# The tile stage of a hybrid decoder layer in two passes: latents, queries, keys and values first, then gate, convolution and scan

## The chip, the cores and the metric

The kernel runs on one core of a Trainium2 chip. The metric is the time of one execution on the device, in microseconds (us); the median of the runs stands for a kernel. A core has TensorE (PE, with PEld for its weight loads), VectorE (DVE), ScalarE (ACT), GpSimd (POOL) and SyncE (SP, which here only issues DMAs). Each runs its own instruction stream in order; the streams meet at semaphores. SBUF and PSUM are the on-chip memories; TensorE writes to PSUM.

## What is computed

One step of one decoder layer in which a Mamba-2 scan (SSD) and a latent attention run side by side on the same input:

```python
z, xbc, dt_raw, c_q, c_kv, kr_raw = project(hp, attn_norm_g[l], w_in[l])      # RMS norm, then one product
xa = silu(causal_conv(xpad, conv_w, conv_b))                                  # 4 taps over x, B, C
dt = softplus(dt_raw + dt_bias); A = -exp(a_log)
acs = cumsum(dt * A)                                                          # per chunk of 128 rows
scores = einsum(C, B) * exp(acs_i - acs_j, causal) * dt_j                     # y_diag = scores @ x
y = (y_diag + y_off + d_skip * x) * silu(z)                                   # y_off from the carried state
q = rmsnorm(rope(rmsnorm(c_q) @ w_uq)); lat = rmsnorm(c_kv)                   # per head
k, v = split(lat @ w_ukv); k = rmsnorm([k, rope(kr_raw)])
```

1024 prompt rows behind 16 learned meta rows take the scan and a causal attention of 8 heads; 8 sample rows attend each to 4096 cached latents in pages. Then come the output product, and a gated FFN with 2816 hidden columns. All is float32.

## The kernel before

The program is a row of stages with a barrier between them: tile stage (`tiles_block`, to 449 us of the span), attention of the prompt (to about 626), paged attention of the 8 samples (to about 1160, one sample in some 66 us), mixing and FFN. The change rewrites the tile stage and touches nothing else but one constant of the loads for the attention.

The tile stage works on nine tiles of rows: tile 0, the odd one, holds the 16 meta rows and the 8 sample rows, tiles 1 to 8 hold 128 prompt rows each. One loop runs over the tiles, and in it every engine has its own fixed order, written out by hand in the function `iteration` of its block. All products of this loop are plain float32 ones (line 777), each of which the trace shows as two rows. For a tile the loop does:

- the RMS norm of x, its eight turns (line 784, transposes on TensorE), and the products with `w_in`: xbc in turned form (6 blocks of 128 columns), z (512 columns), dt with the q latent (392) and the kv latent with the rope key (288). ACT copies each result from PSUM to SBUF;
- the four taps of the convolution on DVE (lines 650 and 652) for tile t+1, and its gate silu as exp on ACT, then +1, a reciprocal (lines 611, 612) and a product on DVE;
- the steps dt of this tile (exp and Ln on ACT, small operations on DVE), their running sum by a product with the triangular `upper`, and the spread of the sums over columns by a product with `ones` of `ud`, which POOL makes (line 408);
- on POOL further: `cz` (line 400), the skip term `dx` (411), the weighted steps `xw` (415), the decayed mask `seg` (420), rope of q and k (386 to 391), the reciprocal roots (352 and 353, an addition and a power), and the norm of q and of k's rope columns (433, 435);
- the norm of both latents on DVE (677, 678), their turns, the products with `w_uq` and `w_ukv`, squares on ACT (568, 576), sums on DVE (711, 713), the norm of k (726), the turns of q and k, and their stores to memory by SP;
- the outputs of the scan (715 to 723), y's norm (752) and the carried state (735, 739).

ACT loads one table set at the start (line 452), named by the kernel, that has Ln and Exp. Ln and Exp stand also in the samples, once each per sample (lines 1554 and 1556, the rstd of the cached keys). There the products are split ones: each factor is held as a high and a low half in the reduced type fp32r, and a product is three matmuls, high by high, high by low, low by high (line 2062), one row of the trace each. SP issues the loads of q, k and v for the attention, three per tile: for the first `EARLY` = 4 tiles ahead of the last tile's stores, for the others in the attention stage.

```python
        for t in range(loads.EARLY):
            loads.load(sp, t)
        store(8)
```

## Time and profile before

| | us |
|---|---|
| median of three runs (2065.2 to 2068.72) | 2067.61 |
| profiled execution, its span | 2057.1 |
| tile stage, to the last store of its compute | 0 to 449 |
| first product of the attention | 455.40 |
| samples, per sample | some 66 |
| TensorE busy over the span | 1963.1 (95%) |
| VectorE, GpSimd, ScalarE busy | 1199.2, 636.7, 625.1 |

The profile shows one execution, engine by engine. A run's time is the span and some 10 us around it. The views used are the table of windows (busy time of each engine in a stretch, with the clock granted to TensorE, 1.00 being 2.4 GHz), the timeline of one engine (when an instruction starts, how long it lasts, how long the engine stood before it and what released it), and the groups of instructions by line and shape. Timeline rows of TensorE overlap: the distance between two starts is the pace, not the length of one.

### The profile page before, as it was taken

The page shows a single profiled execution, that of the slowest core. Times are in us where ns is not written, and L with a number is a line of the kernel's source. Part 1 is how long each engine was busy: PE and PEld are TensorE (multiplying, and loading weights), DVE is VectorE, ACT ScalarE, POOL GpSimd, SP SyncE. Part 2 cuts the span into 40 slices and gives each one's busy share as a digit, 9 for nine tenths or more (in the row PEclk, how much of TensorE's full clock was granted, in tenths as well). Part 3 has the DMA queues.
Part 4 walks back from the last instruction along what each step waited for, and adds up shares of the span by engine and source line. Part 5 has one row for each costly group of instructions (what it writes and reads, how often), then busy time and mean ns, then how long its engine had stood idle before and what let it go on. Part 6 is the DMA issues. An engine that isn't in the chain of part 4 may idle for free. (4 is left out here: it accounts for less than half of the span.)

```text
span 2057.1 us, 35140 instructions
## 1 busy us (share of the span) xinstructions
PE 1963.1 (95%) x13151; PEld 1589.9 (77%) x13151; DVE 1199.2 (58%) x2028; ACT 625.1 (30%) x1313; POOL 636.7 (31%) x582
## 2 busy tenths in 40 slices
PE   7999999769999999999999899999999999999998
PEld 4666666546667777777777687889988998899887
DVE  5676666746765856666667655545444544444444
ACT  2323332315444445444444421211111111111110
POOL 2333444330005533333324432422322232223211
PEclk9999999979999999999999999999999999999999
DMA  6111111165411114332223210221022102210202
GB/s 230 22 40 39 44 39 39 47 152 133 102 51 37 22 47 146 96 92 66 64 64 88 104 42 22 82 62 42 21 61 61 41 20 61 61 40 21 61 20 83
DMA packets 181134, 132.05 MB, mean 64 GB/s; under 512 B 61821, under 2 KB 166062, under 8 KB 180886
## 3 DMA queue, kind: packets, MB, share of 16 engines
q1 hardware_dynamic: 179830, 129.38, 22.1%
q0 software_dynamic: 144, 1.08, 0.3%
q8 instruction: 73, 1.20, 0.2%
q14 instruction: 47, 0.39, 0.1%
q10 hardware_dynamic: 1040, 0.00, 0.0%
HBM read 110.81 MB, written 19.65 MB: 63 GB/s over the span
## 5 line engine op out<-in xcount | busy, mean ns | idle before, releaser
L2684 PE MATMUL sm_ps<-nT_hi,f_gu_hi 128*128 128x344 f32 x1056 | 337.6, 320 | 2.8 <-DVE f_e L2643 2.5
L2684 PE MATMUL sm_ps<-nT_hi,f_gu_lo 128*128 128x344 f32 x1056 | 337.0, 319 | 0.0
L2684 PE MATMUL sm_ps<-nT_lo,f_gu_hi 128*128 128x344 f32 x1056 | 336.9, 319 | 0.0
L1870 POOL TENSOR_TENSOR s_b_latT<-s_b_latT_hi,s_b_latT_lo 128x1024 f32<-128x1024 f32 x64 | 154.0, 2406 | 324.1 <-DVE s_b_latT_lo L1942 324.1
L1969 DVE TENSOR_REDUCE s_b_ssq<-s_b_ksq 128x8 f32<-128x512 f32 x256 | 172.4, 684 | 114.4 <-ACT s_b_ksq L1814 112.4
L1814 ACT ACTIVATE s_b_ksq<-sm_ps 128x512 f32<-128x512 f32 x256 | 153.1, 598 | 204.5 <-PE sm_ps L2062 167.3
L2062 PE MATMUL sm_ps<-s_b_wk_hi,s_b_latT_hi 128*128 128x512 f32 x512 | 207.0, 404 | 5.3 <-ACT s_b_ksq L1814 5.2
L2684 PEld LDWEIGHTS sm_ps<-nT_hi,f_gu_hi 128*128 128x128 f32 x1056 | 198.5, 188 | 4.1 <-DVE f_e L2643 2.8
L2062 PE MATMUL sm_ps<-s_b_wk_hi,s_b_latT_lo 128*128 128x512 f32 x512 | 200.9, 392 | 0.0
L2062 PE MATMUL sm_ps<-s_b_wk_lo,s_b_latT_hi 128*128 128x512 f32 x512 | 200.1, 391 | 0.0
L2684 PEld LDWEIGHTS sm_ps<-nT_lo,f_gu_hi 128*128 128x128 f32 x1056 | 198.1, 188 | 0.4
L2684 PEld LDWEIGHTS sm_ps<-nT_hi,f_gu_lo 128*128 128x128 f32 x1056 | 198.4, 188 | 0.0
L2628 DVE TENSOR_TENSOR h<-sm_ps,h 128x1024 f32<-128x1024 f32 x88 | 107.8, 1224 | 144.5 <-PE sm_ps L2713 144.5
L2639 DVE TENSOR_SCALAR f_e<-f_e 128x344 f32<-128x344 f32 x66 | 28.1, 426 | 226.0 <-ACT f_e L2592 226.0
L2640 DVE RECIPROCAL f_e<-f_e 128x344 f32<-128x344 f32 x66 | 152.0, 2303 | 2.2
L2548 POOL TENSOR_TENSOR f_hid_lo<-f_e,f_hid_hi 128x344 fp32r<-128x344 f32 x66 | 61.5, 932 | 280.0 <-ACT f_hid_hi L2600 280.0
L2713 PE MATMUL sm_ps<-f_wd_hi,f_hid_hi 128*128 128x512 f32 x352 | 140.2, 398 | 0.2 <-issue 0.2
L2713 PE MATMUL sm_ps<-f_wd_lo,f_hid_hi 128*128 128x512 f32 x352 | 138.7, 394 | 0.0
L2713 PE MATMUL sm_ps<-f_wd_hi,f_hid_lo 128*128 128x512 f32 x352 | 138.6, 394 | 0.0
L2137 POOL TENSOR_TENSOR f_gu_lo<-gu_raw,f_gu_hi 128x1024 fp32r<-128x1024 f32 x44 | 106.5, 2441 | 87.1 <-ACT f_gu_hi L2133 86.7
L777 PE MATMUL t_ps<-t_w_in,t_xT 128*128 128x512 f32 (+2 forms) x384 | 130.8, 497 | 0.0
L2062 PEld LDWEIGHTS sm_ps<-s_b_wk_hi,s_b_latT_hi 128*128 128x128 f32 x512 | 96.6, 189 | 27.6 <-issue 6.6
(377 smaller groups left out, 3534.1 us busy)
## 6 DMA issues: line engine op xcount, KB each, us to landing
p_latn<-in_cache_kv_latent SPq DMA_DIRECT2D x256, 128.0 KB, 2.0
gu_raw<-in_w_gate SPq DMA_DIRECT2D x22, 512.0 KB, 4.1
gu_raw<-in_w_up SPq DMA_DIRECT2D x22, 512.0 KB, 5.3
f_wd_raw<-in_w_down SPq DMA_DIRECT2D x11, 1024.0 KB, 5.1
t_w_in<-in_w_in SPq DMA_DIRECT2D x8, 980.0 KB, 10.6
t_x<-in_x_prompt SPq DMA_DIRECT2D x8, 512.0 KB, 4.4
p_krn<-in_cache_k_rope SPq DMA_DIRECT2D x256, 16.0 KB, 1.8
w_raw<-in_w_out SPq DMA_DIRECT2D x8, 512.0 KB, 7.0
```

The costliest lines, as they stand in the source:

```text
L777: ins = pe.matmul(dst, l, r, start=(n == 0), stop=(n == len(lhsT) - 1))
L1814: out(act.activation(ksq[j % 2][:, :], ps[:, 3 + j % 2, :], ACT.Square, scale=QK ** -0.5), "sq_done")
L1870: out(pool.tensor_tensor(out=flat(latT), in0=flat(latT_hi).bitcast(F32), in1=flat(latT_lo).bitcast(F32), op=ALU.add), "sum_done")
L1969: out(dve.tensor_reduce(ssq[p][:, GP * g + j, :], by_head(ksq[j % 2][:, :], NOPE), AXX, ALU.add), "red_done")
L2062: ins = pe.matmul(ps[:, 3 + j % 2, :], l[g % 2][:, c, j, :], w[:, c, :], start=(c == 0 and l is latT_hi and w is wk_hi), stop=(c == 1 and ...
L2137: pool.tensor_tensor(out=self.lo[p][:, j, :, :], in0=self.raw[:, j, :, :], in1=self.hi[p][:, j, :, :].bitcast(F32), op=ALU.subtract).then_ ...
L2548: out(pool.tensor_tensor(out=hid_lo[q][:, fi, cols], in0=e[c][:, :], in1=hid_hi[q][:, fi, cols].bitcast(F32), op=ALU.subtract), "hid_lo_done")
L2628: out(dve.tensor_tensor(out=rows_, in0=ps[0:R, bank:bank + 2, :], in1=rows_, op=ALU.add), "h_added")
L2639: dve_steps(dve, dve.tensor_scalar(e[c][:, :], e[c][:, :], 1.0, None, ALU.add))
L2640: dve_steps(dve, dve.reciprocal(e[c][:, :], e[c][:, :]))
L2684: ins = pe.matmul(ps[:, bank + j, 0:W], w[fi][:, j, k, :], x[:, k, cols], start=(k == 0 and w is gu_hi and x is nT_hi), stop=(k == KD - 1 ...
L2713: ins = pe.matmul(ps[0:R, bank + c, :], x[q][:, fi, col:col + R], w[:, fi, cols], start=(fi == 0 and w is wd_hi and x is hid_hi), stop=(fi ...
```

## The change

The one loop becomes two, and nothing is rolled into a hardware loop any more.

Pass 1 goes over all nine tiles with the last 680 columns of `w_in` only (dt, both latents, rope key): x is turned and split into halves `xh` and `xl` (ACT copies the high one, DVE subtracts), both halves are stored to memory by SP; the latents are normed, turned and split, and q, k and v come out as before. The norm of q and of k's rope columns moves from POOL to DVE. In this pass the other 1280 columns of `w_in`, z and xbc, are split too, one block of 128 rows per tile.

Between the passes the steps of all tiles are worked out at once: exp and Ln over 72 columns, and one product each with `upper` and `ones`.

Pass 2 loads the halves of x back, computes xbc in row form and turns it by six transposes, and z; the first tap of the convolution goes to ACT (six activations with scale and bias), the other three stay on DVE; the gates become (1 + tanh) times a halved value, one DVE operation each; the spread of the sums is a split product, for which POOL makes two `ud` halves; then the scan as before.

All products of projections are split products of three fp32r matmuls. The loads of q, k and v are all nine early ones, since w2's halves lie in their place until then.

```diff
+        def store_x(t):
+            sp.wait_ge(S["xl_done1"], t + 1)
+            sp.dma_start(s["xh"][t - 1], xh[t % 2][:, :, :].bitcast(F32)).then_inc(xT_stored, 16)
+            sp.dma_start(s["xl"][t - 1], xl[t % 2][:, :, :].bitcast(F32)).then_inc(xT_stored, 16)
+
+        def load_turned(t):
+            sp.dma_start(xh[t % 2][:, :, :].bitcast(F32), s["xh"][t - 1]).then_inc(xT_loaded[t % 2], 16)
+            sp.dma_start(xl[t % 2][:, :, :].bitcast(F32), s["xl"][t - 1]).then_inc(xT_loaded[t % 2], 16)
...
+            if t == LAST:
+
+                sp.wait_ge(S["z_ready"], LAST + 1)
+                for n in ("qT", "kT", "v"):
+                    sp.wait_ge(stored[n], 16 * (NT + 2))
+                for i in range(loads.EARLY):
+                    loads.load(sp, i)
+            data("y_normed", t)
+            n = chunk(t - 1)
+            at = 0 if t == 1 else META + (t - 2) * P
...
+        def spread_steps(t):
+            C = chunk(t)
+            after(pool, "bc_ready", t)
+            pool.wait_ge(S["dta_split"], 1)
+            for dst, src in ((ud_hi, dta_hi), (ud_lo, dta_lo)):
+                ins = pool.tensor_tensor(out=dst[:, :, 0:C], in0=bc(upper[:, 0:C], SH, 1),
+                                         in1=bc(src[:, t * SH:(t + 1) * SH].bitcast(F32), C, 2), op=ALU.mult)
+            out(ins, "ud_ready")
...
+        for t in range(NT + 1):
+            if t >= 1:
+                y_norm(t - 1)
+            decayed(t)
+            weighted(t)
+            if t + 2 <= LAST:
+                spread_steps(t + 2)
+            if t < LAST:
+                mask_c(t + 1)
...
-        def add_one_reciprocal(ap):
-
-            dve_steps(dve, dve.tensor_scalar(ap, ap, 1.0, None, ALU.add))
-            dve_steps(dve, dve.reciprocal(ap, ap))
...
+            for j in range(CT):
+                ins = act.activation(conv[:, j, :], raw[t % 2][:, j, 0:P], ACT.Identity, scale=conv_w[:, j, 0:1],
+                                     bias=conv_b[:, j:j + 1])
+            out(ins, "tap_done")
...
+        def copy_z(t):
+            R = rows(t)
+            act.wait_ge(S["z_ready"], t + 1)
+            after(act, "y_done", t - 1)
+            act.activation(z[t % 2][0:R, :], ps[0:R, 2, :], ACT.Copy, scale=0.5)
+            after(act, "z_silu", t)
+            out(act.activation(zex[0:R, :], ps[0:R, 2, :], ACT.Tanh, scale=0.5), "z_tanh")
+
+        def tanh_conv(t):
+            R = rows(t)
+            act.wait_ge(S["conv_done"], t + 1)
+            out(act.activation(ex[:, :, 0:R], conv[:, :, 0:R], ACT.Tanh), "conv_tanh")
...
+        def gate(dst, tanh):
+
+            return dve.scalar_tensor_tensor(out=dst, in0=tanh, scalar=1.0, in1=dst, op0=ALU.add, op1=ALU.mult)
+
+        def silu_conv(t):
+            R = rows(t)
+            dve.wait_ge(S["conv_tanh"], t + 1)
...
+        def norm_heads(t):
+            R = rows(t)
+            dve.wait_ge(S["qk_rstd"], t + 1)
+            dve.wait_ge(S["v_copied"], t + 1)
+            if t == 1:
+                dve.wait_ge(odd_qk, 32)
+            out(dve.tensor_tensor(out=k[0:R, :, 0:NOPE].rearrange("p (b h) d -> p b h d", b=2),
+                                  in0=ps[0:R, 6:8, :].rearrange("p b (h d) -> p b h d", d=NOPE + VD)[:, :, :, 0:NOPE],
+                                  in1=bc(stq[0:R, 3 * H:4 * H].rearrange("p (b h) -> p b h", b=2), NOPE, 3),
+                                  op=ALU.mult), "kn_taken")
+            out(dve.tensor_tensor(out=k[0:R, :, NOPE:QK], in0=bc(kr[t % 2][0:R, :], H, 1),
+                                  in1=bc(stq[0:R, 3 * H:4 * H], ROPE, 2), op=ALU.mult), "k_normed")
+            out(dve.tensor_tensor(out=q[0:R, :, :], in0=q[0:R, :, :], in1=bc(stq[0:R, 2 * H:3 * H], QK, 2),
+                                  op=ALU.mult), "q_normed")
...
+            take_steps(t + 1)
+            head_sums(t)
+            norm_heads(t)
+            norm_latents(t + 1)
+            if t + 2 <= LAST:
+                low_rows(t + 2)
...
+        for t in range(NT + 1):
+            if t >= 1:
+                outputs(t - 1)
+            silu_z(t)
+            if t >= 1:
+                norm_y(t - 1)
+                carry(t - 1)
+            scaled(t)
+            masked(t)
+            if t < LAST:
+                convolve(t + 1)
+                segments(t + 1)
+                silu_conv(t + 1)
...
+        def split_product(dst, hi, lo, w_hi, w_lo, name, before=None):
+
+            for n in range(len(hi)):
+                if before:
+                    before(n)
+                for l, r in ((hi[n], w_hi[n]), (hi[n], w_lo[n]), (lo[n], w_hi[n])):
+                    ins = pe.matmul(dst, l, r, start=(n == 0 and l is hi[n] and r is w_hi[n]),
+                                    stop=(n == len(hi) - 1 and l is lo[n]))
+            if name:
+                out(ins, name)
...
+        for t in range(NT + 1):
+            if t > 0:
+                turn_heads(t - 1)
+            turn_latents(t)
+            if t < LAST:
+                project_queries(t + 1)
+            else:
+                project_z(0)
+            up_queries(t)
+            up_latents(t)
+            if t < LAST:
+                project_latents(t + 1)
+            if t + 2 <= LAST:
+                turn_x(t + 2)
...
+        for t in range(NT + 1):
+            if t < LAST:
+                project_xbc(t + 1)
+            if t >= 1:
+                state_in(t - 1)
+            turn_conv(t)
+            if t < LAST:
+                turn_xbc(t + 1)
+                spread(t + 1)
+            outer(t)
+            if t < LAST:
+                project_z(t + 1)
+            scan_outputs(t)
+        state_in(LAST)
...
-    EARLY = 4
+    EARLY = NT + 1
```

ACT, in the samples (the function `rstd` of the sample block, outside of the diff): `s_b_rs` is the rstd of a page group's keys, L1554 and L1556 of before are L1894 and L1896 of after, and `ksq` the squares that free TensorE's PSUM. Before:

```order
L1799 ACTIVATE s_b_latT_hi<-sm_ps 128x2x256 [waits t_cl_squared]
L1814 ACTIVATE s_b_ksq<-sm_ps 128x512 [waits t_clT_copied0,t_clT_ready0] x4
L1818 ACTIVATE s_b_scs_2608<-sm_ps 128x128 [waits t_clT_copied1]
L1554 ACTIVATE s_b_rs<-s_b_ssq_2602 128x256 [waits t_acs_copied]
L1556 ACTIVATE s_b_rs<-s_b_rs 128x256 [waits t_z_silu]
L1799 ACTIVATE s_b_latT_hi<-sm_ps 128x2x256 [waits t_cl_squared,t_z_exp]
```

and after:

```order
L2139 ACTIVATE s_b_latT_hi<-sm_ps 128x2x256 [waits t_kr_taken]
L2154 ACTIVATE s_b_ksq<-sm_ps 128x512 [waits t_clT_ready1,t_cl_normed] x4
L2158 ACTIVATE s_b_scs_4854<-sm_ps 128x128 [waits t_clh_done0]
L1894 ACT_TABLE_LOAD
L1894 ACTIVATE s_b_rs<-s_b_ssq_4848 128x256 [waits t_q_copied]
L1896 ACT_TABLE_LOAD
L1896 ACTIVATE s_b_rs<-s_b_rs 128x256 [waits t_xh_done1]
L2139 ACTIVATE s_b_latT_hi<-sm_ps 128x2x256 [waits t_kr_taken,t_xh_done0]
```

Each of the two now has a table load ahead of it; the compiler has placed them, and there are eight such pairs.

DVE, q, k and latents (`t_stq` the sums of squares per head, `t_cq` and `t_lat` the normed latents). Before, from the norm of one tile's k to the next tile's latents:

```order
L726 TENSOR_TENSOR t_k<-t_ps,t_stq 128x8x64 [waits t_v_copied,t_qk_rstd]
L735 TENSOR_TENSOR t_state<-t_state,t_dts 64x256 [waits t_last_exp,t_st_ready]
L739 TENSOR_TENSOR t_state<-t_state,t_ps 64x256 [waits t_dve_steps]
L666 TENSOR_TENSOR t_dts<-t_dq,t_dt_b 128x8 [waits t_dq_copied]
L668 TENSOR_SCALAR t_dts<-t_dts 128x8 [waits t_dt_exp]
L611 TENSOR_SCALAR t_ex<-t_ex 128x768 [waits t_conv_exp]
L612 RECIPROCAL t_ex<-t_ex 128x768 [waits t_dve_steps]
L674 TENSOR_TENSOR t_conv<-t_conv,t_ex 128x768 [waits t_dve_steps]
L227 ISA [waits t_cl_rstd]
L677 TENSOR_SCALAR t_cq<-t_dq,t_stc 128x384 [waits t_stored_lat]
L678 SCALAR_TENSOR_TENSOR t_lat<-t_kv,t_stc,t_kvn_g 128x256
```

and after, in pass 1, from the sums of one tile's heads to the split of the next tile's turned latents:

```order
L827 TENSOR_REDUCE t_stq<-t_qsq 128x8 [waits t_q_squared]
L835 TENSOR_TENSOR t_k<-t_ps,t_stq 128x8x64 [waits t_v_copied,t_qk_rstd]
L839 TENSOR_TENSOR t_k<-t_kr,t_stq 128x8x32
L841 TENSOR_TENSOR t_q<-t_q,t_stq 128x768
L801 TENSOR_SCALAR t_cq<-t_ps,t_stc 128x384 [waits t_cl_rstd]
L804 SCALAR_TENSOR_TENSOR t_lat<-t_ps,t_stc,t_kvn_g 128x256 [waits t_kr_taken,t_stored_lat]
L780 TENSOR_TENSOR t_xl<-t_ps,t_xh 128x512 [waits t_xh_done0]
L780 TENSOR_TENSOR t_xl<-t_ps,t_xh 128x512 [waits t_xh_done1]
L819 TENSOR_SCALAR t_qT<-t_ps,t_gqk 96x512 [waits t_qT_ready0,t_stored_qT]
L819 TENSOR_SCALAR t_qT<-t_ps,t_gqk 96x512 [waits t_qT_ready1]
L811 TENSOR_TENSOR t_cll<-t_ps,t_clh 128x512 [waits t_clh_done0]
L811 TENSOR_TENSOR t_cll<-t_ps,t_clh 128x128 [waits t_clh_done1]
```

The norms of k's rope columns and of q now stand on DVE between the head rstd and the latents of the next tile, and the split of x and of the turned latents has come behind them.

POOL and DVE around the convolution. Before, POOL in one tile, from `ud` on:

```order
L408 TENSOR_TENSOR t_ud<-t_upper,t_dts 128x1024 [waits t_dt_done]
L411 TENSOR_TENSOR t_dx<-t_xs,t_d_skip 128x512 [waits t_xs_copied]
L415 TENSOR_TENSOR t_xw<-t_xdt,t_dts 128x512 [waits t_xdt_ready,t_decay_exp]
L420 TENSOR_TENSOR t_seg<-t_seg,t_cbm 128x512 [waits t_cb_taken,t_seg_exp]
L420 TENSOR_TENSOR t_seg<-t_seg,t_cbm 128x512
L352 TENSOR_TENSOR t_stx<-t_stx,t_eps 128x1 [waits t_x_squared]
L353 TENSOR_TENSOR t_stx<-t_stx,t_mhalf 128x1 [waits t_pool_steps]
L386 TENSOR_TENSOR t_rp<-t_q,t_cs_now 128x128 [waits t_q_copied]
L387 TENSOR_TENSOR t_rp<-t_q,t_cs_now 128x128
```

After, POOL in pass 2, from the decayed mask `t_seg` on:

```order
L464 TENSOR_TENSOR t_seg_85<-t_seg_85,t_cbm 128x512 [waits t_cb_taken,t_seg_exp]
L464 TENSOR_TENSOR t_seg_85<-t_seg_85,t_cbm 128x512
L472 TENSOR_TENSOR t_xw<-t_xdt,t_dts 128x512 [waits t_xdt_ready]
L476 TENSOR_TENSOR t_dx<-t_xs,t_d_skip 128x512 [waits t_y_done,t_xs_copied]
L447 TENSOR_TENSOR t_ud_hi<-t_upper,t_dta_hi 128x1024 [waits t_dta_split,t_bc_ready]
L447 TENSOR_TENSOR t_ud_lo<-t_upper,t_dta_lo 128x1024
L455 TENSOR_TENSOR t_cz<-t_conv,t_gmask 128x256 [waits t_yo_ready,t_conv_silu]
L389 TENSOR_TENSOR t_sty<-t_sty,t_eps 128x2 [waits t_y_squared]
L390 TENSOR_TENSOR t_sty<-t_sty,t_mhalf 128x2 [waits t_pool_steps]
```

and DVE in pass 2, from the scaled x `t_xdt` and the mask `t_cbm` on (each of the three rows on `t_conv` with five more of its kind behind it):

```order
L967 TENSOR_TENSOR t_xdt<-t_xs,t_dts 128x512 [waits t_xw_ready,t_xs_copied]
L973 TENSOR_TENSOR t_cbm<-t_ps,t_upper 128x256 [waits t_cb_ready]
L865 SCALAR_TENSOR_TENSOR t_conv<-t_raw_71,t_sT,t_conv 128x128 [waits t_tap_done]
L865 SCALAR_TENSOR_TENSOR t_conv<-t_raw_71,t_sT,t_conv 128x128 [waits t_dve_steps]
L865 SCALAR_TENSOR_TENSOR t_conv<-t_raw_71,t_sT,t_conv 128x128 [waits t_dve_steps]
L922 TENSOR_SCALAR t_seg_84<-t_ps,t_dts 128x128 [waits t_bc_ready]
L922 TENSOR_SCALAR t_seg_84<-t_ps,t_dts 128x128 x7
L876 SCALAR_TENSOR_TENSOR t_conv<-t_ex,t_conv 128x768 [waits t_conv_tanh]
```

Before, POOL's operations on `seg` came after DVE's segments and the rope of q behind them; now POOL's `t_seg`, `t_xw`, `t_dx` and two `t_ud` follow DVE's `t_cbm` at once (the wait for `cb_taken`), and DVE's convolution of the next tile stands in the same place.

## Rows read from the trace of the kernel before

**Rows 1.** Windows: busy us (x instructions) of PE, PEld, DVE, ACT, POOL; PEclk, DMA, GB/s.

```profile
0.00:40.00 40.00, 29.06 (x206) 20.47 (x207) 18.06 (x51) 8.05 (x18) 5.21 (x21) 0.91 0.79 296
...
200.00:300.00 100.00, 94.56 (x473) 65.93 (x473) 68.69 (x151) 31.16 (x80) 38.30 (x60) 1.00 0.13 40
...
627.00:1100.00 473.00, 466.82 (x3795) 370.52 (x3797) 308.35 (x564) 223.57 (x436) 176.97 (x87) 1.00 0.28 73
```

**Rows 2.** Timeline of PE, one tile; start us, us, engine, line, out<-in, count [idle before <-releaser].

```profile
206.48 1.04 PE L784 MATMUL t_ps<-t_ident,t_x 128*128 128x128 f32 x8
...
224.92 7.03 PE L777 MATMUL t_ps<-t_w_in,t_xT 128*128 128x512 f32 x16
...
253.53 0.71 PE L784 MATMUL t_ps<-t_ident,t_x 128*128 128x128 f32 x5
```

**Rows 3.** Timeline of PE in the samples, a split product.

```profile
700.04 0.39 PE L2062 MATMUL sm_ps<-s_b_wk_hi,s_b_latT_hi 128*128 128x512 f32 x1
700.27 0.39 PE L2062 MATMUL sm_ps<-s_b_wk_lo,s_b_latT_hi 128*128 128x512 f32 x1
```

**Rows 4.** Groups of DVE by form, 100 to 400 us: busy us, mean ns | idle before.

```profile
L735 DVE TENSOR_TENSOR t_state<-t_state,t_dts 64x256 f32<-64x256 f32 x12 | 5.0, 421 | 24.5 <-PE t_ps L777 24.4
...
L726 DVE TENSOR_TENSOR t_k<-t_ps,t_stq 128x512 f32<-128x512 f32 x6 | 4.2, 692 | 5.0 <-POOL t_stq L353 5.0
```

**Rows 5.** Timeline of POOL, the q rope and head rstd of one tile.

```profile
206.19 0.46 POOL L386 TENSOR_TENSOR t_rp<-t_q,t_cs_now 128x128 f32<-128x128 f32 x1 [9.50 <-ACT t_q L455]
...
211.37 2.91 POOL L353 TENSOR_TENSOR t_stq<-t_stq,t_mhalf 128x16 f32<-128x16 f32 x1
```

**Rows 6.** Windows of PE around two of its waits: busy us, PEclk, DMA, GB/s.

```profile
397.00:400.00 3.00, 0.79 (x3) 0.94 0.13 51
400.00:406.00 6.00, 4.32 (x15) 0.50 0.00 0
1169.00:1172.00 3.00, 0.51 (x3) 1.00 1.02 393
1172.00:1178.00 6.00, 5.64 (x30) 1.00 0.36 122
```

**Rows 7.** Timelines: DVE's convolve, DVE's L1593 alone, POOL and DVE's L1593 together.

```profile
246.52 5.07 DVE L652 SCALAR_TENSOR_TENSOR t_conv<-t_raw,t_sT,t_conv 128x128 f32<-128x128 f32 x18
...
713.16 0.42 DVE L1593 TENSOR_TENSOR s_b_ssq<-s_b_ssq,s_b_rs 128x256 f32<-128x256 f32 x1
...
1165.45 2.57 POOL L1055 TENSOR_TENSOR w_lo<-w_raw,w_hi 128x1024 fp32r<-128x1024 f32 x1
...
1165.82 2.49 DVE L1593 TENSOR_TENSOR s_b_ssq<-s_b_ssq,s_b_rs 128x256 f32<-128x256 f32 x1
```

**Rows 8.** Groups of POOL by form, 100 to 400 us.

```profile
L420 POOL TENSOR_TENSOR t_seg<-t_seg,t_cbm 128x512 f32<-128x512 f32 x14 | 17.5, 1269 | 13.1 <-ACT t_seg L558 13.1
L408 POOL TENSOR_TENSOR t_ud<-t_upper,t_dts 128x1024 f32<-128x1024 f32 x6 | 11.4, 1896 | 0.0
```

**Rows 9.** Timelines of SP (loads ahead of the attention) and PE (its first product).

```profile
412.83 0.33 SPq L1022 DMA_DIRECT2D a_k<-s_kT  x1
...
424.60 1.79 SPq L1024 DMA_DIRECT2D a_v<-s_v  x1
...
455.40 6.51 PE L1376 MATMUL a_ps<-a_k,a_q 96*128 96x128 f32 x24 [7.20 <-POOL p_ident L1251]
```

**Rows 10.** Timeline of ACT, the start.

```profile
0.82 1.28 ACT L452 ACT_TABLE_LOAD   x1 [0.82 <-PEq L2785]
```

**Rows 11.** Timelines of ACT and PE in the samples.

```profile
705.90 0.42 ACT L1554 ACTIVATE s_b_rs<-s_b_ssq 128x256 f32<-128x256 f32 x1
...
707.63 0.60 ACT L1814 ACTIVATE s_b_ksq<-sm_ps 128x512 f32<-128x512 f32 x1
...
707.98 0.39 PE L2062 MATMUL sm_ps<-s_b_wk_hi,s_b_latT_lo 128*128 128x512 f32 x1
708.38 0.47 PE L2062 MATMUL sm_ps<-s_b_wk_hi,s_b_latT_hi 128*128 128x512 f32 x1
```

More of the change, by code:

```diff
@@ new lines, in exp_seg, with copy_xs @@
+        def exp_seg(t):
+            C = chunk(t)
+            act.wait_ge(S["seg_done"], t + 1)
+            own = seg[t % 2][0:C, :, 0:C]
+            out(act.activation(own, own, ACT.Exp), "seg_exp")
+        def copy_xs(t):
+            R = rows(t)
+            nb = 2 if t == 0 else 1
+            act.wait_ge(S["bT_ready"], t + 1)
+            copy(bn[0:R, 0:nb * P], ps[0:R, 5, 0:nb * P], "bn_copied")
+            act.wait_ge(S["xs_ready"], t + 1)
+            after(act, "dx_ready", t)
+            copy(xs[0:R, :], ps[0:R, 2, :], "xs_copied")
@@ L598, in _ @@
[L598 to L603 removed]
+        square_x(0)
+        square_x(1)
+        high_rows(0)
+        act.wait_ge(gain_loaded, 16)
+        for kd in range(KD):
+            high_w1(kd)
+            if kd == 0:
+                high_rows(1)
+        square_queries(0)
+        square_latents(0)
@@ new lines, in _ @@
+        copy_keys(LAST - 1)
+        high_w2(BEFORE)
+        high_latents(LAST)
+        for kd in range(BEFORE + 1, KD):
+            high_w2(kd)
+        act.wait_ge(taps_loaded, 16 * 2)
+        out(act.activation(neg_a[:, :], neg_a[:, :], ACT.Exp), "a_exp")
+        act.wait_ge(S["dt_taken"], LAST + 1)
+        out(act.activation(dtt[:, AV, :, :], dts[:, V, :, :], ACT.Abs), "dt_abs")
+        act.wait_ge(S["dt_abs"], 1)
+        out(act.activation(dtt[:, U, :, :], dtt[:, AV, :, :], ACT.Exp, scale=-1.0), "dt_exp")
@@ L772, in _ @@
+        outputs(LAST)
+        norm_y(LAST)
+        carry(LAST)
     @block.tensor
```

1280 lines of the change are left out of this document (710 added, 570 removed).

## Prediction

> **What bounds the kernel now.** I read the table of stages first [rows 1]. From 200 to 300 us, in the middle of the tile stage, TensorE is busy 94.56 of 100 us at full granted clock, VectorE 68.69, GpSimd 38.30, and the DMA engines 13%: the stage goes by TensorE's instructions, and what VectorE is spared there (the reciprocals, the steps per tile) moves nothing by itself. From 627 to 1100 us, in the samples, TensorE is busy 466.82 of 473 us: there any delay handed to TensorE is paid in full. Then one tile on TensorE [rows 2]: the turns of x stand at 206.48 and 253.53, so a tile costs 47.05 us. The eight products of 512 columns for z take 7.03 us, 0.88 each, while a split product of 512 columns in the samples follows the one before after 0.227 us [rows 3]: three of them take 0.68 us in the place of 0.88.
>
> **The change, part by part.** Everything is set against the profiled execution: its span is 2057.1 us, the median of the runs 2067.61, so 10.5 us lie outside of the span and I add them at the end.
>
> *TensorE's work.* By columns at 0.227 us for 512 (an estimate for the narrower ones) pass 1 has, per tile, 24 products of 392 (4.2 us), 24 of 288 (3.1), 18 of 384 (3.1), 12 of 512 (2.7) and 29 turns at 0.13, from eight in 1.04 [rows 2], which is 3.8: 17 us. Pass 2 has 24 × (0.227 + 0.227 + 0.114) = 13.6, eleven turns 1.4, four spread products 0.9 and the scan's small products some 4.5: 20.4 us. Together 37.4 in the place of 47.05. Were TensorE the bound in both passes, eight tiles would save 77 us. The steps for all tiles at once and the tanh gates leave work on ACT, DVE and POOL that nobody waits for now; I cost them at nothing in the tiles, and what the tanh does elsewhere stands below. The two halves of x go to memory and back, under a DMA share of 13% [rows 1] and a full period ahead: nothing.
>
> *Pass 1 is a closed loop, and not TensorE's.* DVE has the norm of the latents of tile t queued behind the norm of q and k of tile t-1 (the second order piece), which waits for GpSimd's head rstd; and q of tile t comes only after these latents. One round: DVE's k, k rope and q norms at 0.69 per 512 columns [rows 4] take 2.1 us, the 16 turns of heads 2.1, the turn of the latents 0.6, the next tile's 392-column products 4.2, the q products 3.1, with hand-overs 12.3. ACT's copy of q, 768 columns at 0.60 per 512 [rows 11], is 0.9. From the first rope operation on q to the end of the rstd the trace has 206.19 to 214.28, 8.1 us [rows 5]. And ACT now takes k's squares and v after the 2.7 us of their products, ahead of the squares of q: 2.7 + 0.6 + 0.6 + 0.4 is 4.3, where copy and rope are done after 3.6, so 0.7 more. Sum 22.0, while TensorE has 17 us of work and waits twice. Its clock is the open term: from 397 to 400 us it worked 0.79 of 3 us, and from 400 to 406 was granted 0.50, the 1.2 GHz level; from 1169 to 1172 it worked part of the time too, and from 1172 to 1178 had 1.00 [rows 6]. At half clock for part of the products a round gets from 0 to 2.3 us longer; I take 1.2: **23.2 us a period** (bounds 21.5 to 24.3).
>
> *Pass 2.* TensorE needs 20.4. DVE's order per tile, by rows 4 and 7: outputs 4 × 0.69, gate of z 0.7, a wait for y's rstd on ACT and GpSimd (estimated at twice that, 1.4), y's norm 0.7, state 4 × 0.42, scaled x 0.7, mask 0.4, convolve, segments 8 × 0.28, gate 1.0. Without the convolve this is 11.6; the convolve alone takes 5.07 for its 18 operations [rows 7], so 16.7, and TensorE would lead. But GpSimd starts its decayed, weighted and spread operations at the very mask after which DVE's convolve starts (the third order piece): 2 × 1.27 + 2 × 0.95 (512 columns, half of the 1.90 for 1024) + 2 × 1.90 = 8.2 us [rows 8]. In the trace a DVE operation on two SBUF tensors that meets a GpSimd tensor operation ends just after that one does: L1593 takes 2.49 us at 1165.82, under a GpSimd subtraction of 2.57 from 1165.45, where it takes 0.42 at 713.16 [rows 7]. So GpSimd's six operations hold six of the convolve's, and convolve takes between 5.1 (no holding) and 8.2 + 0.3 + 12 × 0.28 = 11.9. Period 20.4 to 23.5. I take 22.8, nearly full holding, since the row at 1165.82 is held to the end.
>
> *Between and around.* The prologue stays with the loads, whose share is 0.79 over the first 40 us [rows 1]: 40 (37 to 43). From the last full round of pass 1 to the end of the odd tile's scan: one more round 23, what the last splits of the weights hold up 3, xbc of the odd tile 8, its turn and copies 2, its convolve 8 (48 operations on DVE, most of them shorter than 0.28), steps, segments and scan 8: 52 (47 to 56). After the last scan: SP has all 27 loads of q, k and v in one block ahead of the store of y that DVE's last norm waits for. Before, twelve issues ran from 412.83 to 426.39 [rows 9], 1.13 us each; 27 take 30.5, and the block starts somewhat more than a period before the last scan ends, so it shows by some 6 us: 18 to the attention's first product, 12 without it. Nothing in the attention that I read waits for these loads now, so I book no gain there.
>
> Sum: 40 + 7 × 23.2 + 52 + 8 × 22.8 + 18 = 455 us, and the first product of the attention is at 455.40 now [rows 9]. **The tile stage comes out level**; all lower ends add to 410, all upper ones to 475, and they don't fall together: I reckon ±20.
>
> *The samples, which the diff does not touch.* The first order piece shows it: with Tanh in the program, ACT loads a table set before Ln (L1554 of before) and another before Exp of every sample, 16 loads in the place of none; before has one in all, of 1.28 us [rows 10]. Is there slack? At 705.90 Ln follows its predecessor without a wait; the square of 707.63 is late, and TensorE's product of 708.38 comes 0.40 us after that of 707.98, in a stream with a pace of 0.227 [rows 11, 3]: it waits already. So each sample gets 2 × 1.28 = 2.57 us longer, seven times: **18.0 us**. The eighth pair, at the end, falls where TensorE waits for the last sample's softmax anyway [rows 6]; I give it 0 (up to 2.6). Below: none, if the loads ran while ACT is idle, against which the row at 705.90 speaks. Above: a load that makes ACT run empty before and fill after costs more than its row; I take twice the row as the upper end, 36.
>
> Span 2057.1 + 0 + 18 = 2075, with the 10.5 outside: **2086 us**.
>
> **The rivals.** *(a) VectorE isn't held, and TensorE leads again.* The place is DVE's queue, the convolve in pass 2 above all. For it: the GpSimd operation of the row at 1165.45 is twice as long as most here, and each must be met at its start to hold for long. Then pass 2 goes at 20.4, and pass 1, with unheld norms and waits too short for the lower clock, at its lower end of 21.5: 7 × 1.7 + 8 × 2.4 = 31 less, 2055. It is faster than now as soon as the two periods together come below 43.6 us, in the place of 46.0, which is where the 18 us are paid back. Against: the rows say "held" wherever such a pair meets.
>
> *(b) The loads cost more than their row.* Each load would stop ACT for twice its time, while TensorE waits for the squares: 36 in the place of 18, so 2104. For it: in the order the load stands between two activations on the same data path, and a table can't change under a running activation. Against: no row of before has a load between two activations. The Trainium skill, "ScalarE: Activation LUTs", section "What ACT_TABLE_LOAD costs", gives 1283 ns for the load, as the row of this trace does, and besides a drain of 1380 ns, together 2.66 us for every switch; seven samples by that are 37 us, an estimate from that page, and no run here has shown the drain.
>
> *(c) The loads don't show.* ACT would take them while it waits. Then 2068, no change. Against: the rows at 705.90 and 708.38.
>
> *(d) Both passes at the upper ends*, the clock at half in pass 1 and full holding in pass 2: 7 × 1.1 + 8 × 0.7, and 4 between them, 17 more: 2103.
>
> **How the numbers follow.** Forecast 0.46, at 2086 with its own range 2072 to 2100. (a) 0.22, (b) 0.18, (c) 0.07, (d) 0.07. The range reaches into (a) and (b): 2052 to 2110. A measurement can tell about 0.2% from no change, some 4 us. Faster than that: (a) for the most part and the low end of (c), 0.22; within: the rest of (c) and the low end of the forecast, 0.10; slower: 0.68.
>
> **What the profile will show.** Steps right: twenty table loads on ACT, with sixteen in the samples, and TensorE idle before the products there by some 2.6 us a sample more; in pass 1 turns of x some 23 us apart, TensorE busy about 75%, waiting for the q and k norms and for the squares, its clock below 1.00; in pass 2 a convolve of 10 us or more for 18 operations, beside GpSimd's, and periods of 22 to 24; all 27 loads in one block on SP, and the attention's first product at 455 ± 20. I am wrong if the convolve keeps its 5 us, if pass 1's rounds come below 21 us, so that the first attention product moves to 430 or before, or if the samples keep their length.

## The result, and the profile after

The changed kernel takes 2104.49 us (median of 4 runs, 2102.41 to 2110.0) against 2066.40 for the kernel before (4 runs, 2064.89 to 2068.72): a ratio of 1.0182, interval 1.0163 to 1.0202, 38.1 us slower. The prediction was 2086, range 2052 to 2110, slower by 0.68. The direction and the range held; the sum had 18 us of the slowdown, and some 20 were not in it.

One correction to the base comes first. In every run that lists both, the time is 1.7 us above the span. The profiled execution of before, with its span of 2057.1, was thus one of some 2059 us, 7 us quicker than the median of before; the "10.5 us outside" of the prediction were mostly that. Spans differ by 45.1 us, medians by 38.1.

In a table, from landmarks in both traces (before, then after):

| stretch | before | after | difference |
|---|---|---|---|
| start to the attention's first product | 455.40 | 467.49 | +12.1 |
| from there to the first sample's Ln | 250.5 | 253.5 | +3.0 |
| seven sample intervals, Ln to Ln | 454.2 | 478.1 | +23.9 |
| last Ln to the end | 897.0 | 903.1 | +6.1 |
| span | 2057.1 | 2102.2 | +45.1 |

Windows of after, with the columns of [rows 1]; the second is pass 1, the third pass 2:

```profile
0.00:40.00 40.00, 27.53 (x126) 19.68 (x127) 17.44 (x27) 19.59 (x35) 13.57 (x32) 0.91 0.63 218
68.00:200.00 132.00, 107.66 (x638) 101.42 (x635) 58.04 (x93) 51.20 (x114) 55.10 (x110) 0.94 0.46 149
261.00:440.00 179.00, 149.92 (x797) 123.52 (x796) 153.58 (x313) 65.12 (x150) 73.05 (x68) 0.97 0.25 70
627.00:1100.00 473.00, 445.61 (x3633) 353.32 (x3634) 288.45 (x537) 226.97 (x424) 164.23 (x80) 0.98 0.25 69
```

TensorE has lost its lead in the tiles: 107.66 of 132 us busy in pass 1 at a granted clock of 0.94, 149.92 of 179 in pass 2, where VectorE has 153.58. In the samples, whose code the diff doesn't touch, it falls from 466.82 of 473 us [rows 1] to 445.61.

*Pass 1.* GpSimd's head rstd marks the rounds, and TensorE's waits say what closes them (timeline of POOL, one tile's rstd and that of the sixth tile after it; then PE's waits from 60 to 200 us: who waited for whom, us in total, times, longest):

```profile
67.99 2.92 POOL L390 TENSOR_TENSOR t_stq<-t_stq,t_mhalf 128x16 f32<-128x16 f32 x1
...
200.63 2.91 POOL L390 TENSOR_TENSOR t_stq<-t_stq,t_mhalf 128x16 f32<-128x16 f32 x1
```

```profile
PE t_ps L1067 <- DVE t_k L839: 22.1, 6, 3.7
PE t_ps L1067 <- DVE t_xl L780: 2.3, 2, 1.1
```

Six rounds of 22.1 us lie between these two (the one ahead of them, from the odd tile, is longer), each with a wait of 3.7 us for the norm of k, as the loop in the prediction has it. A part of the products behind that wait goes at half clock:

```profile
111.15 1.04 PE L1067 MATMUL t_ps<-t_ident,t_x 128*128 128x128 f32 x8
...
117.60 1.91 PE L1067 MATMUL t_ps<-t_ident,t_q 128*96 128x128 f32 x8
```

Eight turns take 1.04 us ahead of the wait and 1.91 after it; from 117.3 to 120.0 the granted clock is 0.50.

*Between the passes.* GpSimd's spread for the next tile meets two operations of the odd tile's first tap on DVE; the others of their kind take 0.28 us:

```profile
235.29 2.00 DVE L863 TENSOR_SCALAR t_conv<-t_raw,t_sT 128x16 f32<-128x16 f32 x1
...
235.37 1.90 POOL L447 TENSOR_TENSOR t_ud_hi<-t_upper,t_dta_hi 128x1024 fp32r<-128x1024 f32 x1 [4.38 <-PE t_ps L1049]
```

*Pass 2.* DVE's convolve and GpSimd's six operations beside it:

```profile
344.81 0.42 DVE L973 TENSOR_TENSOR t_cbm<-t_ps,t_upper 128x256 f32<-128x256 f32 x1
346.23 11.21 DVE L865 SCALAR_TENSOR_TENSOR t_conv<-t_raw,t_sT,t_conv 128x128 f32<-128x128 f32 x18 [0.99 <-ACT t_conv L644]
357.36 2.16 DVE L922 TENSOR_SCALAR t_seg<-t_ps,t_dts 128x128 f32<-128x128 f32 x8
...
345.38 2.60 POOL L464 TENSOR_TENSOR t_seg<-t_seg,t_cbm 128x512 f32<-128x512 f32 x2 [3.63 <-DVE t_cbm L973]
347.94 1.09 POOL L472 TENSOR_TENSOR t_xw<-t_xdt,t_dts 128x512 f32<-128x512 f32 x1
348.99 1.08 POOL L476 TENSOR_TENSOR t_dx<-t_xs,t_d_skip 128x512 f32<-128x512 f32 x1
350.04 1.94 POOL L447 TENSOR_TENSOR t_ud_hi<-t_upper,t_dta_hi 128x1024 fp32r<-128x1024 f32 x1
351.94 1.94 POOL L447 TENSOR_TENSOR t_ud_lo<-t_upper,t_dta_lo 128x1024 fp32r<-128x1024 f32 x1
```

The 18 operations that took 5.07 us [rows 7] take 11.21, and GpSimd is busy under them until 353.88. The scans of the middle tiles follow at 23.38 us (350.85, 374.23, 397.60 on TensorE); the first and the last of the eight periods are 20.6.

*The end of the stage.* SP's block of 27 loads, the store of y behind it, and who waits (timelines of SP, DVE and PE):

```profile
419.43 0.33 SPq L1362 DMA_DIRECT2D a_k<-s_kT  x1
...
454.93 1.57 SPq L1364 DMA_DIRECT2D a_v<-s_v  x1
456.59 0.37 SPq L372 DMA_DIRECT2D s_ys<-t_ys  x1
...
459.76 0.62 DVE L946 TENSOR_SCALAR t_ys<-t_y,t_sty 128x256 f32<-128x256 f32 x2 [13.26 <-DMA s_ys<-t_ys]
...
462.08 0.69 PE L1067 MATMUL t_ps<-t_ident,t_state 128*128 128x128 f32 x2 [14.84 <-DVE t_state L959]
467.49 2.71 PE L1716 MATMUL a_ps<-a_k,a_q 96*128 96x128 f32 x11 [4.72 <-POOL p_ident L1591]
```

The block takes 37.2 us (419.43 to 456.59), 1.38 a load; DVE's last norm waits 13.26 us for the store behind it.

*A sample.* The stretch of [rows 11], on ACT and PE:

```profile
719.65 1.28 ACT L1894 ACT_TABLE_LOAD   x1
720.95 0.42 ACT L1894 ACTIVATE s_b_rs<-s_b_ssq 128x256 f32<-128x256 f32 x1
721.38 1.28 ACT L1896 ACT_TABLE_LOAD   x1
722.68 0.42 ACT L1896 ACTIVATE s_b_rs<-s_b_rs 128x256 f32<-128x256 f32 x1
...
724.70 0.47 PE L2402 MATMUL sm_ps<-s_b_wk_hi,s_b_latT_hi 128*128 128x512 f32 x1 [2.67 <-ACT s_b_ksq L2154]
...
726.21 0.63 PE L2402 MATMUL sm_ps<-s_b_wk_hi,s_b_latT_lo 128*128 128x512 f32 x1
726.63 0.63 PE L2402 MATMUL sm_ps<-s_b_wk_hi,s_b_latT_hi 128*128 128x512 f32 x1
```

Each load is one row of 1.28 us, and Ln and Exp follow within 0.02 us. TensorE waits 2.67 us, what the two loads take, and behind the wait some products follow one another after 0.42 us where [rows 3] have 0.23.

### The profile page after: what moved, and what is told of

It reads as the page before. It is cut to its first block and busy times, and to the rows that moved or that the text cites. A ratio compares the mean times of both kernels' runs of the same rounds, so it can differ in the third digit from the quotient of the medians.

```text
span 2102.2 us, 34830 instructions
## 1 busy us (share of the span) xinstructions
PE 1940.7 (92%) x13117; PEld 1631.3 (78%) x13117; DVE 1184.3 (56%) x1948; ACT 682.2 (32%) x1350; POOL 640.7 (30%) x567
## 3 DMA queue, kind: packets, MB, share of 16 engines
q0 software_dynamic: 144, 1.08, 0.2%
## 5 line engine op out<-in xcount | busy, mean ns | idle before, releaser
L2282 DVE TENSOR_TENSOR s_b_latT_lo<-sm_ps,s_b_latT_hi 128x512 fp32r<-128x512 f32 x128 | 82.5, 684 | 74.5 <-ACT s_b_latT_hi L2139 74.3
```

Source lines behind the costliest of these rows:

```text
L2282: out(dve.tensor_tensor(out=latT_lo[g % 2][:, :, 2 * bank:2 * bank + 2, :], in0=ps[:, bank, :].rearrange("p (c j t) -> p c j t", c=2, t=P) ...
```

## The experiments

**The samples: two loads, one, none.** Three kernels: after with one explicit load of the set that has both Ln and Exp, ahead of the samples; before with another set loaded there, so that the same two loads come in each sample; before with one load in each.

```diff
@@ samples, ACT (e1: after; e2: before, with "exp_and_others")
     def _(act):
+        act.preload_act_table_set("natural_log_exp_and_others")
         act.wait_ge(w_loaded, 16 * N_W)
@@ softmax of a sample, ACT (e2b: before)
+        act.preload_act_table_set("natural_log_exp_and_others")
         act.wait_ge(self.S["ssq_done"], b + 1)
```

> The changed kernel with one table set, the one that holds Ln and Exp, loaded once at the start of the samples; the 16 loads there are gone. Theory A (the loads, and the half clock that follows the wait they cause, are what the samples lost): 33 us of the 45 in the span go, the rest of the loss is the tile stage's 12; time 2072, ratio to the kernel before 1.003 (1.000 to 1.006). Rival B (the samples became longer for another reason, such as the addresses or the loads of the pages, and the table loads ran mostly beside other work): still above 2085.

> The kernel before, with nothing but another table set loaded at the start of the samples, so that each sample's Ln and Exp need a load each. Theory A: it gets longer by what the changed kernel lost behind the attention, 30 to 34 us, and the time is 2097 to 2101; TensorE waits about 2.5 us longer per sample and runs some 3 us at half clock after it. Rival B: under 10 us longer.

> The kernel before with one table load per sample, of the set that is loaded already, ahead of Ln. It tells apart what a load costs from what the clock adds. If the cost is the load alone, 1.28 us in each of seven samples, 9 us (2075). If any added wait also costs the half clock of theory A, 0.9 us a sample more: 15 us (2082). If a load were to empty the engine for a second time its length: 18 or more.

Measured: e1 2081.40 us, 23.1 less than after (ratio to before 1.0068, 1.0051 to 1.0085), where I had expected 33: the samples gave back what they had lost, the last stretch (901.5 us, 903.1 in after) hardly anything; e2 2092.09, 25.6 more than before (1.0116, 1.0096 to 1.0136), below what was expected of it; e2b 2076.09, 9.6 more (1.0049, 1.0031 to 1.0067). Ln's row of each, with its first and last start, in the order after, e1, e2, e2b:

```profile
L1894 ACT ACTIVATE s_b_rs<-s_b_ssq x8: 417/418/419, 720.9 to 1199.1; 128x256 f32<-128x256 f32 x8
```

```profile
L1894 ACT ACTIVATE s_b_rs<-s_b_ssq x8: 417/419/420, 719.3 to 1172.8; 128x256 f32<-128x256 f32 x8
```

```profile
L1554 ACT ACTIVATE s_b_rs<-s_b_ssq x8: 417/418/420, 717.9 to 1193.9; 128x256 f32<-128x256 f32 x8
```

```profile
L1555 ACT ACTIVATE s_b_rs<-s_b_ssq x8: 417/418/418, 714.7 to 1178.0; 128x256 f32<-128x256 f32 x8
```

Seven intervals take 478.1, 453.5, 476.0 and 463.3 us (454.2 before). One load costs 9.1/7 = 1.3 us a sample, its own row; two cost 3.1 to 3.4. The surplus is in single samples. Their intervals in after are about 68.6 to 68.9 in two and 70 to 71 in four (65.9 in before, the last, shorter one left out), and the granted clock of the 10 us from each Ln tells them apart; here the first sample's and the second's:

```profile
720.95:730.95 10.00, 7.33 (x50) 5.31 (x49) 4.36 (x9) 5.62 (x11) 2.38 (x1) 0.83 0.00 0
791.12:801.12 10.00, 7.29 (x57) 5.58 (x56) 5.81 (x13) 6.62 (x12) 2.40 (x1) 1.00 0.43 116
725.40:729.00 3.60, 3.60 (x10) 2.56 (x9) 1.57 (x3) 0.60 (x1) 1.96 (x1) 0.53 0.00 0
```

Of the first seven samples four of after's have 0.83 there (the first, fourth, fifth and sixth), two of e2's, and none of e1's and e2b's; the eighth is left out, since TensorE waits for its softmax anyway. In all traces of this document with two loads a sample it is 21 of 49, in those with one load or none 0 of 49. In the last row TensorE, busy throughout, was granted 0.53, near the 1.2 GHz level, right behind its wait of 2.67 us. So two loads cost 2.7 us, and in some of the samples 1.5 more, where TensorE came back from the wait at half clock. That the loads are the cause is shown from both sides; why the clock falls behind some of these waits and not behind others stays open.

**The convolve.** The two spread operations of GpSimd in pass 2 are made on ACT, which has 65 us of work in 179 there.

```diff
@@ pass 2, GpSimd
-            if t + 2 <= LAST:
-                spread_steps(t + 2)
@@ pass 2, ACT, behind first_tap(t + 1)
+                if t + 2 <= LAST:
+                    spread_on_act(t + 2)
```

`spread_on_act` makes 16 copies of `upper`, each times one column of the step.

> The 16 spread operations of the steps (two GpSimd operations of 1.94 us per tile) for tiles 2 to 8 are made on ACT as 16 products by a scalar; GpSimd keeps its four others in pass 2. Theory A, a VectorE operation on two SBUF tensors that meets a GpSimd operation is held to that one's end: the convolve, 11.2 us for 18 operations, loses two of six holds, comes to about 8 us (7 to 9), the period of pass 2 goes from 23.4 to 20.5 to 21.5, and seven periods give 13 to 20 us less: 2085 to 2091. Rival B, the convolve is slow for another reason (its strided operands, or ACT's first tap): convolve and period stay, 2104. Rival C, ACT's 16 more operations make ACT the late one in the period: convolve shorter, but the period stays above 23.

Measured: 2081.19 us (2078.43 to 2082.91), 23.3 less than after, more than theory A had; ratio to before 1.0077 (1.0060 to 1.0093).

```profile
352.65 7.70 DVE L874 SCALAR_TENSOR_TENSOR t_conv<-t_raw,t_sT,t_conv 128x128 f32<-128x128 f32 x18 [1.22 <-ACT t_conv L642]
...
351.58 2.60 POOL L464 TENSOR_TENSOR t_seg<-t_seg,t_cbm 128x512 f32<-128x512 f32 x2 [3.62 <-DVE t_cbm L982]
354.13 1.09 POOL L472 TENSOR_TENSOR t_xw<-t_xdt,t_dts 128x512 f32<-128x512 f32 x1
355.19 1.09 POOL L476 TENSOR_TENSOR t_dx<-t_xs,t_d_skip 128x512 f32<-128x512 f32 x1
...
357.26 1.08 PE L1058 MATMUL t_ps<-t_state,t_cz 128*128 128x256 f32 x4
377.35 1.08 PE L1058 MATMUL t_ps<-t_state,t_cz 128*128 128x256 f32 x4
```

The convolve falls from 11.21 to 7.70 us, by 3.5, where GpSimd's two operations took 3.9, and each of the six middle periods, 23.2 to 23.4 us before, falls to 20.09: 19.5 us together, which is theory A's upper end. From the odd tile's scan to the attention's first product it is 186.0 us against 207.2, so 21.2 of the 23.3 lie there. The operations on DVE are the same; what left is GpSimd's company. Rivals B and C fall.

**Pass 1 in another order.** The next tile's latents are normed ahead of this tile's heads, and its queries projected ahead of the turns of the heads, with ACT's and GpSimd's orders to match.

```diff
@@ pass 1, DVE
-                keep_queries(t - 1)
                 low_latents(t)
+                norm_heads(t - 1)
+                keep_queries(t - 1)
...
-            norm_heads(t)
@@ pass 1, TensorE
             turn_latents(t)
             if t < LAST:
                 project_queries(t + 1)
+                if t > 0:
+                    turn_heads(t - 1)
@@ pass 1, GpSimd
-            head_rstd(t)
             if t < LAST:
                 latent_rstd(t + 1)
+            head_rstd(t)
```

> In pass 1 the next tile's queries are projected ahead of the turns of this tile's heads, and VectorE norms the next tile's latents ahead of this tile's heads, so that GpSimd's head rstd is no more between the two. Theory A, pass 1 is a closed loop through the head norm, and TensorE's wait of 3.7 us for the norm of k is that loop: the round goes from 22.45 to about 20 (19.5 to 20.7), 12 to 18 us less in seven rounds: 2087 to 2093. Rival B, the loop closes elsewhere (the rope of q, or the latents' rstd behind GpSimd's other work): TensorE's wait moves to another place and the round stays within 0.7 us of 22.45: 2100 to 2105.

Measured: 2096.42 us (2091.16 to 2102.38), 8.1 less than after (ratio to before 1.0139, 1.0119 to 1.0159); between the two. The rounds go from 22.45 to 21.47 us, seven of them 6.9. PE's waits in the same stretch:

```profile
PE t_ps L1070 <- DVE t_xl L782: 18.9, 6, 3.2
PE t_ps L1070 <- DVE t_k L841: 6.2, 1, 6.2
```

The wait for k is gone from all rounds but one, and one of 3.2 us for the low half of x has come: DVE makes that behind the norm of the next latents, which waits for their rstd, which waits for the last products. The head norm did close the loop, as theory A has it, and behind it stood a second loop of nearly the same length, as B has it.

**The block of loads.** Of the loads of q, k and v, those of four tiles, not of all nine, stand ahead of the store.

```diff
-    EARLY = NT + 1
+    EARLY = 4
```

> The changed kernel with the loads of q, k and v of four tiles, in the place of nine, ahead of the store of y; the other five stand in the attention as in the kernel before. If the block on SP holds the last norm of y (13.26 us of waiting for the store in the profile), the attention starts 11 to 13 us earlier and the time is 2092. Rival: the attention then waits for the five late loads, or the barrier waits for something else: 2100 to 2105.

Measured: 2090.70 us (2089.65 to 2091.62), 13.8 less than after (ratio to before 1.0110, 1.0093 to 1.0127). From the odd tile's scan to the attention's first product it is 196.9 us against 207.2, so some 10 of the 13.8 are this block; in the trace a further 3.8 lie ahead of the scan, where the code is the same, and are scatter.

**Together.**

```diff
@@ e7: one table set, EARLY = 4
@@ e6: those, spread_on_act, pass 1 in the other order, and
-        copy_z(0)
         act.wait_ge(S["dt_w"], 1)
         out(act.activation(dtt[:, LN, :, :], dtt[:, W, :, :], ACT.Ln), "dt_ln")
+        copy_z(0)
```

> One table set for the samples, and the block of loads of q, k and v begun four tiles ahead, both together. Measured apart they gave 23.1 and 13.8 us. If the two costs are apart (one in the samples, one at the end of the tile stage), they add: 2067 to 2069, level with the kernel before. If part of the earlier start only moved a wait that the samples hid, less: 2072 or more.

> All four together (one table set for the samples, loads four tiles ahead, spread on ACT, pass 1 in the other order), and the steps' Ln ahead of the first copy of z. If the four are apart: 2104.5 less 23, 14, 13 to 20 and 12 to 18 is 2030 to 2042, below the kernel before (2066). If pass 2 and pass 1 share what they wait for (GpSimd or ACT late in both), 2050 to 2060. Above 2066 only if neither pass moves.

Measured: e7 2067.60 us (10 runs, ratio to before 1.0007, 0.9994 to 1.0020): the two gains add to the microsecond, and level with before. e6 2042.05 us (2040.14 to 2044.33), ratio 0.9883 (0.9866 to 0.9900), 24 us faster than before. The single gains would add to 68 and 62 were found (with Ln ahead of the copy two of the tile stage's table loads are gone as well; that edit was not run alone); the attention's first product is at 428.21 in its trace.

**The feed-forward, 5.8 us that no term had.** The last stretch, whose code is the same in both, was 6.1 us longer. TensorE's waits from 1290 us on, of before and then of after:

```profile
PE sm_ps L2684 <- DVE f_e L2643: 2.5, 1, 2.5
```

```profile
PE sm_ps L3024 <- DVE f_e L2983: 7.1, 5, 2.4
```

Four new waits of 1.1 to 1.3 us, one at each of the loop's four returns, some 140 us apart, in all 4.7. The returns cost more than these waits. Four trips of the loop, in the chain of work that ended last, of before and then of after:

```profile
1361.45 1.00 PE sm_ps L2695 x8
...
1911.18 1.00 PE sm_ps L2695 x8
```

```profile
1400.80 1.00 PE sm_ps L3035 x8
...
1956.30 1.00 PE sm_ps L3035 x8
```

They take 549.7 us in before, 137.4 a trip, and 555.5 in after, 138.9 a trip: 5.8 more, nearly the whole of the 6.1. At the first of the new waits, DVE's operation had ended at 1516.25, and TensorE went on at 1516.69, so DVE can't be the whole reason. The waits are in every variant of after shown above (0.8 to 1.4 us each), and in neither variant of before. In the same stretch the instruction queue differs: from 1600 to 1750 us it has, in after,

```profile
q8 instruction: 10, 0.16, 0.5%
```

and in before no packet at all. That led to four runs which only move the loop's place in TensorE's code, by waits on a semaphore long reached (two to an instruction).

```diff
+        for _ in range(192):
+            pe.wait_ge(S["consts"], 1)
         parts_in_loop(pe, part, PARTS)
```

> The changed kernel with 96 more instructions on TensorE (waits on a semaphore long reached) ahead of the loop of the feed-forward, which moves where the loop's code begins. In the trace of the changed kernel the instruction queue brings about 10 packets of 16.4 KB for every trip of that loop (150 us), and TensorE stands still 1.1 to 1.3 us in each; in the trace of before it brings none after the first trip. The loop is 1613 instructions of 64 B, 6.3 such packets long: by its place in the code it touches seven or eight of them, and in the changed kernel its last instruction stands three ahead of an eighth. Theory A, the loop's place decides whether its code stays loaded: moved so that it touches seven and ends in the middle of the seventh, the packets after the first trip and the four waits go, 4 to 5 us less: 2099 to 2101. Rival B, the waits have nothing to do with the code's place: the four waits stay, 2104 to 2105.

> The changed kernel with 32 more instructions ahead of the feed-forward's loop, which now reaches 29 instructions into an eighth packet. Theory A: the packets and the four waits stay, the time as well, 2104. Rival B, any shift would do: they go, 2100.

> The kernel before with 64 more instructions ahead of the feed-forward's loop, so that the loop touches eight packets of code in the place of seven. Theory A: some 10 packets a trip appear in the feed-forward, with four waits of 1.1 to 1.3 us, 4 to 5 us more: 2070 to 2071. Rival B: none, 2066.

> The version with all four changes, 96 more instructions ahead of the feed-forward's loop. Theory A: 4 to 5 us less than that version's 2042.05: 2037 to 2038. Rival B: 2042.

Measured: 2112.83, 2118.54 (one run), 2086.61 (ratio to before 1.0105) and 2051.52 us. Every one of them came out slower than its parent, by 8.3, 14, 21.0 and 9.5: the times I expected are all wrong, since the padding is itself not free. Behind it TensorE stands still once, ahead of the first products that follow: 10.4, 13.9 and 17.3 us with 32, 64 and 96 instructions, however the releaser is named, where the parents stand 2.4 to 2.5. Whether that is the waits themselves or the fetch of their code the runs don't tell. The packets and the waits came and went as theory A has it, though not always four of them. TensorE's waits in the feed-forward, e8_after_pad192, then e8_before_pad128:

```profile
PE sm_ps L3024 <- POOL f_gu_lo L2477: 17.3, 1, 17.3
PE sm_ps L3035 <- issue: 1.0, 1, 1.0
```

```profile
PE sm_ps L2684 <- issue: 17.4, 5, 13.9
PE sm_ps L2684 <- DVE f_e L2643: 4.2, 4, 1.2
```

In the first the four waits have gone, and there is no instruction packet from 1600 to 1750 us. In the second, a variant of before, eight waits have come, two at each return (4.2 us and, under "issue" beside the one of 13.9, 3.5), with 10 packets in that stretch; a trip takes 139.7 to 140.0 us. In e9_all_pad192 waits and packets are gone too; the variant with 32 instructions kept both, as expected, and has eight waits in the place of four. The stop and the trips together give 9.1, 12.7, 20.9 and 9.6 us, against the 8.3, 14, 21.0 and 9.5 measured. So the place of the loop's code decides over these waits; what a lower time would need is the shift without the padding's cost, which wasn't tried.

## Why the prediction was right, and where it was not

The direction was right by its mechanism, the loads in the samples; the size was held in part by luck. 2104.49 lies above the forecast's own range of 2072 to 2100, and inside the stated one only since that reached into rival (b). In spans the sum was short by 27 us, 2075 against 2102.2, and the 10.5 added outside, where 1.7 belong, hid 8.8 of them.

**The samples.** The mechanism was right: sixteen loads, ACT without slack, TensorE waiting. The term of 2 × 1.28 = 2.57 a sample measured 2.7, and none of it was hidden; rival (c) is gone. The mis-sized step is what the wait does to TensorE: I weighed the clock in pass 1 and forgot it here, where a stream without gaps got one of 2.67 us. That makes 23.9 in place of 18.0. Rival (b) has nearly the measured time, 2104, and the wrong mechanism: a load does not stop ACT for twice its row. The Trainium skill, "ScalarE: Activation LUTs", section "What ACT_TABLE_LOAD costs", adds a drain of 1380 ns to each load that switches sets; the 1283 ns agree with the rows here, while Ln starts 0.02 us behind its load and the two loads of a sample, each a switch of sets, cost 2.7 us together where no lower clock follows, so no such drain shows here.

**The tile stage**, "level", came out 12.1 later, and three of before's variants, with the same tile stage as before, have the attention's first product at 457.6, 459.4 and 460.0 and not at 455.4: some 8 are the change's, 4 the quick execution of before. Term by term:

| term | predicted | measured |
|---|---|---|
| prologue, to the odd tile's head rstd | 40 | 46.4 |
| pass 1, seven rounds | 162.4 | 157.2 |
| to the odd tile's scan | 52 | 57.8 |
| pass 2, eight periods | 182.4 | 182.3 |
| last scan to the attention's first product | 18 | 23.9 |

- Pass 2: its reason, the holding, was right. I took 11.2 us for the convolve and it has 11.21; the rest of DVE's order, with its waits, takes 12.2 and not 11.6, so the six middle periods are 23.2 to 23.4, and that eight of them average 22.8 is luck: the first and the last are 20.6, which I hadn't told apart. On the holding: e3 took away two of GpSimd's six operations and nearly all of their 3.9 us came off. The Trainium skill, "SBUF — State Buffer", section "SBUF: two separate sides", calls the port pair of these two engines an exclusive lock that the loser waits for in full, and names operations on two SBUF inputs among its takers; the rows agree, with 11.21 beside six GpSimd operations, 7.70 beside four, 5.07 alone [rows 7]. Rival (a), TensorE in the lead, has its conditions shown false in pass 2; rival (d) has nearly its upper end there, and not in pass 1.
- Pass 1: the loop through the head norm is confirmed by e5, at 22.45 a round (I took 23.2). The six rounds of 22.1 are as long as my sum before its clock term of 1.2, though some products did go at half clock, so another of its terms was too large. What I had not seen is the second loop through the latents, 1 us shorter.
- The prologue and the transition were too short by 6 each. The prologue wasn't tested; with the same code it ends between 42.8 and 46.5 us in seven traces, so part of its 6 is scatter. In the transition the stretch to the end of the odd tile's xbc (230.2) took 27 us where I had 34, and the one from there to its scan 31 where I had 18. TensorE has the next tile's xbc and z in the latter, 8.7 and 6.7 us, which I didn't list, and waits 3.3 us for the odd tile's convolve, two of whose operations GpSimd's spread holds for 2.0 and 1.9 us; I counted them as short ones. Two table loads that I had booked nowhere stand on ACT from 216 to 219 us, while TensorE works without a wait.
- The end: the step of 1.13 us a load, from twelve of them [rows 9], was the failed one. Twenty-seven took 1.38 each, and the block showed by 12 rather than 6 us (10 by e4). The pace is not one number: in after the first twelve took 1.08 each and the other fifteen 1.61; in before, too, the first six of the twelve took 4.5 us and the other six 9.1, so that pace, 1.5 a load from the seventh on, gives 36.5 for the 27, near the 37.2 measured.

**The rest.** The eighth pair was booked at 0, and e2, which has it, takes 897.1 us from the last Ln to the end where before takes 897.0. A load ahead of the first Ln is 1.3 of the 3.0 us there. The 5.8 us of the feed-forward's loop had no term: I took code that the diff does not touch to cost the same, and its place had moved. Some 2 us of the 45.1 stay unexplained in these two stretches, nearly all ahead of the first Ln, and that stretch is 250.5 to 254.3 us in six traces without loads in the samples and 253.5 to 258.3 in seven with two, so a single trace doesn't settle them.

## What to carry to other kernels

An activation function brought in anywhere is paid where the loader's choice of tables changes: look through the whole program's order for the loads, and name the set that serves the stage (here one line gave 23 us back). Work sent to GpSimd to relieve VectorE is not free where VectorE works on SBUF tensors at the same moment: put it on ACT, as here, or beside VectorE's PSUM work (the segments of before, line 697, read PSUM and take 0.34 us with a GpSimd operation beside them and without; moving GpSimd's work there wasn't tried). And a wait of 2 to 3 us put into a dense stream of products is to be priced with the half clock that may come after it.
